# Six of eight blocks of a down projection stream their moving columns, and write their sums, in interleaved orders

## The diff under test

`project_wide` takes an order of two numbers (a, c). With it, the 512 columns are seen as a pieces, each cut in runs of c adjacent columns; the matmul takes the first run of every piece, then the second run of every piece, and so on. The same view is put on the moving operand and on the PSUM bank, so each sum lands where it did before. Blocks 1 to 6 of the down projection get the orders (2, 2), (2, 8), (2, 32), (8, 8), (32, 2) and (2, 128). Blocks 0 and 7, the matmuls of 256 columns and every other caller stay as they were.

```diff
+COLUMN_ORDERS = {1: (2, 2), 2: (2, 8), 3: (2, 32), 4: (8, 8), 5: (32, 2), 6: (2, 128)}
...
-            def project_wide(name, k, rhs, ready=None):
+            def project_wide(name, k, rhs, ready=None, order=None):
 
                 ps = claim(name)
                 hi, lo = rhs
+
+                def columns(wide):
+
+                    return wide.rearrange("p (a b c) -> p b a c", a=order[0], c=order[1]) if order else wide
+
                 for i in range(k):
                     chunk = at["chunk"]
                     w_hi, w_lo = take()
                     if ready:
                         ready(i)
                     if i % 2 == 0:
-                        give_back(mm(ps[:, 0:2 * T], w_hi, both(hi[:, i, :], lo[:, i, :]), i == 0), chunk)
+                        give_back(mm(columns(ps[:, 0:2 * T]), w_hi, columns(both(hi[:, i, :], lo[:, i, :])), i == 0), chunk)
                         ins = mm(ps[:, 0:T], w_lo, R(hi[:, i, :]))
                     else:
                         give_back(mm(ps[:, 0:T], w_lo, R(hi[:, i, :])), chunk)
-                        ins = mm(ps[:, 0:2 * T], w_hi, both(hi[:, i, :], lo[:, i, :]), stop=i == k - 1)
+                        ins = mm(columns(ps[:, 0:2 * T]), w_hi, columns(both(hi[:, i, :], lo[:, i, :])), stop=i == k - 1)
                 done(ins, name)
...
             for m in range(KD):
-                project_wide(f"w2_{m}", KF, hidden_parts, (lambda i: pe.wait_ge(hidden_ready, i + 1)) if m == 0 else None)
+                project_wide(f"w2_{m}", KF, hidden_parts, (lambda i: pe.wait_ge(hidden_ready, i + 1)) if m == 0 else None,
+                             COLUMN_ORDERS.get(m))
```

## The computation

```python
def first_block(x, c, ...):
    ...
        u2 = rms_norm(h, norm2_g[layer]) * (1 + scale2) + shift2
        ff = jnp.square(jax.nn.relu(u2 @ mlp_w1[layer])) @ mlp_w2[layer]   # 1024 -> 4096 -> 1024
        h = h + gate2 * ff
    return h
```

## Baseline

| | before |
|---|---|
| median of 3 runs | 1048.1 us (1047.56 to 1050.31) |
| profiled execution, span | 1048.2 us |
| TensorE matmul busy | 1026.5 us (98%), 6894 matmuls |
| TensorE weight load busy | 933.6 us (89%) |
| VectorE busy | 804.9 us (77%) |
| ScalarE busy | 615.5 us (59%) |
| HBM read, written | 205.14 MB, 3.16 MB |

### Profiler output for the unedited kernel

How to read it: one execution, slowest core, us unless ns; L and a number is a source line. 1 busy time by engine, 2 the same in 40 slices (tenths; PEclk the granted TensorE clock), 3 DMA queues, 4 the chain that set the end, 5 groups by cost and what they waited for, 6 DMA issues and landing times.

```text
span 1048.2 us, 18924 instructions
## 1 busy us (share of the span) xinstructions
PE 1026.5 (98%) x6894; PEld 933.6 (89%) x6894; DVE 804.9 (77%) x1478; ACT 615.5 (59%) x1145; POOL 49.0 (5%) x74
## 2 busy tenths in 40 slices
PE   6999999999999999999999999999999999999998
PEld 5998989998988888988888889899999998888887
DVE  6987988877988655498887868567777868888753
ACT  5478789445656445466564457695654466565532
POOL 1011100011100000000000010000000020000000
PEclk8999999999999999999999999999999999999999
DMA  9997755666866666566665555545444555666663
GB/s 363 397 352 279 244 196 172 202 223 216 311 206 185 191 190 186 173 196 188 191 191 186 180 178 162 160 146 163 135 121 142 162 161 184 195 185 192 189 186 116
DMA packets 58508, 209.46 MB, mean 200 GB/s; under 512 B 7056, under 2 KB 8464, under 8 KB 57913
## 3 DMA queue, kind: packets, MB, share of 16 engines
q1 hardware_dynamic: 52616, 185.24, 55.5%
q0 software_dynamic: 5808, 23.09, 6.3%
HBM read 205.14 MB, written 3.16 MB: 199 GB/s over the span
## 4 chain that ended last, share of the span: by engine, by line
PE 88%; DVE 7%; ACT 3%; DMA 1%; issue 1%; DVEq 0%; ACTq 0%; SPq 0%
PE bank L691 87%; DVE ring_rounded L1856 3%; ACT rounded_rounded L1406 1%; PE bank L1038 1%; DMA ring<-in_stream 1%; DMA x<-in_x_t 0%; DVE ada_ring L2175 0%; DVE ada_ring L1912 0%; DVE body L1893 0%; ACT u_rounded L1463 0%; DVE body L2084 0%; DVE body_rounded L1900 0%; ACT body L1565 0%; DVE kcat L1986 0%; DVE part L2408 0%
## 5 line engine op out<-in xcount | busy, mean ns | idle before, releaser
L691 PE MATMUL bank<-u_rounded,rounded_rounded 128*128 128x256 f32 (+1 forms) x2152 | 508.8, 329 | 3.8 <-DVE ring_rounded L1856 3.4
L1856 DVE TENSOR_TENSOR ring_rounded<-ring,rounded_rounded 128x1024 fp32r<-128x1024 f32 x326 | 396.9, 1225 | 121.7 <-ACT rounded_rounded L1406 109.4
L1406 ACT ACTIVATE rounded_rounded<-ring 128x1024 fp32r<-128x1024 f32 x326 | 342.0, 1054 | 110.6 <-PE bank L691 90.7
L691 PE MATMUL bank<-u_rounded,ring_rounded 128*128 128x256 f32 x1504 | 352.3, 282 | 0.0
L691 PEld LDWEIGHTS bank<-u_rounded,rounded_rounded 128*128 128x128 f32 x2152 | 334.8, 189 | 7.6 <-issue 4.2
L691 PE MATMUL bank<-body_rounded,rounded_rounded 128*128 128x256 f32 (+1 forms) x1296 | 322.3, 336 | 2.0 <-DVE body_rounded L2114 1.3
L691 PEld LDWEIGHTS bank<-u_rounded,ring_rounded 128*128 128x128 f32 x1504 | 284.4, 189 | 36.8
L691 PE MATMUL bank<-body_rounded,ring_rounded 128*128 128x256 f32 x952 | 217.5, 281 | 0.0
L691 PEld LDWEIGHTS bank<-body_rounded,rounded_rounded 128*128 128x128 f32 x1296 | 201.7, 189 | 4.1 <-DVE body_rounded L2114 1.7
L691 PEld LDWEIGHTS bank<-body_rounded,ring_rounded 128*128 128x128 f32 x952 | 179.1, 188 | 26.3
L1660 ACT ACTIVATE part<-bank 128x256 f32<-128x256 f32 x65 | 24.9, 383 | 79.2 <-PE bank L691 79.2
(11 more groups left out here) (269 smaller groups left out, 883.8 us busy)
## 6 DMA issues: line engine op xcount, KB each, us to landing
ring<-in_stream SPq DMA_DIRECT2D x328, 512.0 KB, 4.1
ada_ring<-in_ada POOLq DMA_DIRECT2D x32, 512.0 KB, 5.7
body<-in_ada SPq DMA_DIRECT2D x8, 512.0 KB, 8.5
ada_ring<-in_ada SPq DMA_DIRECT2D x6, 512.0 KB, 7.6
mem_parts_kept<-body_rounded POOLq DMA_DIRECT2D x2, 1024.0 KB, 5.7
body_rounded<-mem_parts_kept POOLq DMA_DIRECT2D x2, 1024.0 KB, 5.4
x<-in_x_t SPq DMA_DIRECT2D x2, 512.0 KB, 4.6
body<-in_mem_t SPq DMA_DIRECT2D x2, 512.0 KB, 6.2
```

The costliest lines, as they stand in the source:

```text
L691: return nc.tensor.matmul(out, lhs, rhs, start=start, stop=stop, skip_group_check=True)
L1406: a(R(slot_round(q)), slot_weights(n), ACT.Copy).then_inc(slot_rounded, 1)
L1856: v.tensor_tensor(R(w), w, R(slot_round(q)), ALU.subtract).then_inc(slot_split, 1)
```

## Expected

The prediction took TensorE to bound the kernel in the down projection. Its one term, 192 x 0 ns = 0 us, left the time at 1048.1 us, said as 1048.3 us with scatter, range 1046.0 to 1061.0.

## On the chip

The edit cost 1.1% of the run time.

The changed kernel takes 1059.59 us, median of 4 runs (1058.19 to 1061.41), against 1048.69 us (1047.56 to 1050.31) for the kernel before, also of 4 runs. The ratio is 1.0112, with a 95% interval of 1.0095 to 1.013: slower by about 1%. The two medians lie 10.9 us apart.

What follows compares the result with a forecast made beforehand.

Steps and rivals of the forecast that it cites:

- the likeliest case: Whole kernel: time unchanged within 0.3%, at 1048.3 us; chance 0.67.
- TensorE alone sets the time here: Down projection, about 347.4 to 436.6 us: TensorE busy end to end, so any matmul gain or loss reaches the end.
- a term of 192 x 0 ns: Wide matmuls of blocks 1 to 6, 67 us of the span: new orders walked at the same rate, 0 us.
- No sum meets one that is still on its way: Accumulating bank: a column's previous sum lies at least 256 columns back in each order, so no addition waits.
- The way to slower: Jumps between short runs cost rate: 64 matmuls at half rate, about 230 ns more each, 15 us, 1063 us; slower 0.28.
- the pairing: Read and write of wide matmuls: every run holds two or more adjacent floats, so both sides keep neighbours in pairs; rate unchanged.

## Review

### Why the prediction was right on the range and wrong on the likeliest case

**TensorE alone sets the time here, and a change of a matmul reaches the end one for one: right.** The stretch from first to last wide matmul of the down projection grew from 88.95 to 100.09 us, by 11.14 us, and the median by 10.9 us, from 1048.69 to 1059.59. TensorE stayed busy throughout at a granted clock of 1.00, the chain remained one piece of its matmul line, and the matmuls of 256 columns kept their mean, 281 and 285 ns.

**The 192 wide matmuls walk the new orders at the old rate, a term of 192 x 0 ns: wrong, and this is the step that failed.** They took about 10.8 us more. The term rested on every run holding two or more adjacent floats, so that both sides keep their neighbours in pairs. That was enough for the write and not for the read. With the order on the write alone the kernel took 1047.44 us, ratio 0.9996 (0.9984 to 1.0009); with the order on the read alone 1059.07 us, against 1047.25 us before, and a down projection of 100.08 us. The main cause of the slowdown, 9.6 of the 11 us, is that the read of the moving columns behaves as if it fetched aligned groups of four floats, 16 bytes, at 1.7 to 1.8 ns each in most orders, and an order that leaves a group half used and returns to it later pays for it twice. Plain order fetches 128 groups for 512 columns in 231 ns (two matmuls in 0.46 us); runs of two floats in 32 pieces fetch 256 in 430 ns. In further kernels runs of two floats in 4 to 128 pieces took 0.86 to 1.02 us for two matmuls, and runs of four in 32 pieces 0.45. Two reads settle that it is the group: swapping the two halves of each group, 256 runs of two floats but 128 fetches, took 0.47 us for two matmuls, while runs of four floats that start two floats late, 128 runs but 256 fetches, took 0.89.

The Trainium skill, Advanced Engine Details and Errata, section SBUF Cachelines, gives SBUF lines of 16 bytes, says that accesses to the same line go at full speed, and that at least two hits on a line absorb the latency. The size of the line agrees with these runs. That two hits are enough does not: each visit of the orders with runs of two has two, and two matmuls took up to 1.02 us instead of 0.46. In these runs a visit was free, or nearly so, only where it used all four floats, or where the next one took the other half of the same group; visits of three were not tried.

**No sum meets one that is still on its way: the outcome right, the reason wrong.** The prediction said that the same column's last sum lies at least 256 columns back in each order. For the two orders with more than two pieces it does not. In the order of 32 pieces column 240 is the 241st of the narrow matmul and the 31st of the wide one behind it, 46 columns apart. With these writes alone two wide matmuls still took 0.46 us, so 46 columns were far enough, and the interleaved writes were free. The Trainium skill, Advanced Engine Details and Errata, section PSUM Cachelines, says both that any non-contiguous pattern significantly slows a matmul and that every two consecutive elements should be contiguous. The run agrees with the second, for runs of two floats, and speaks against the first.

**The way to slower was named, and its size missed by two fifths.** It was a half rate in the 64 matmuls with runs of two floats, 230 ns each, 15 us in all and 1063 us. The half rate was nearly reached in the block of 32 pieces, 200 ns more for a matmul and 6.4 us in all, but only 100 ns and 3.2 us in the block of 2 pieces: 9.6 us for both. The other orders added about 1.2 us by the same reading. A rate was assumed from the length of the runs alone. With 2 pieces the read returns to a group one run after leaving it, and part of the second fetch may be saved; no run shows what decides this. It is luck that the time stayed inside the range, whose upper end of 1061.0 us lay under the prediction's own slower case of 1063: had the block of 2 pieces cost what 4 pieces did in another kernel, 0.91 us for two matmuls in place of 0.66, the time would have been about 4 us longer, near 1063.6 us by this estimate.

**The chances.** Within 0.3% got 0.67 and slower 0.28. The argument for an unchanged read rested on the pairing, and the rows behind it show wide matmuls in plain order only, none that reads short runs. An untested rate on the engine that bounds the stretch was worth more doubt than that.

### What to carry to other kernels

Where TensorE bounds a stretch, price the read of the moving operand in aligned groups of 16 bytes, not in columns or jumps. The 128 fetches for 512 rounded float32 columns take no longer than the plain stream, and each further one cost 1.5 to 1.8 ns here (0.8 ns with 2 pieces, 2.2 with 8). An interleaved order is nearly free when each visit to a group uses all four floats (two matmuls 0.45 to 0.53 us, 0.55 at worst, against 0.46), and costs 1.4 to 2.2 times the time when it uses two. The six orders were free on the write side, with runs of two floats or more (1047.44 against 1047.25 us), so an interleave that has to be somewhere belongs on the PSUM side.

### What the runs showed of the hardware

- Starting 512 columns two floats off the alignment of a group cost next to nothing when they were read in a row (0.47 us for two matmuls against 0.46), but nearly doubled the time of runs of four (0.89 us) and made runs of eight 1.4 times as long (0.65 us).
- Three things are open. With runs of two floats, 2 pieces took 0.66 us and 4 pieces 0.91, so a group seems to be kept over one other fetch in part of the cases, and hardly over three. And 8 pieces, 256 bytes apart, were slower than more or fewer: 1.02 us with runs of two and 0.55 with runs of four, where 16 pieces took 0.90 and 0.48. The step itself adds 13 to 15% there, by a mechanism that no run isolates. And orders that visit each group once still cost a little in the changed kernel, 0.01 to 0.03 us for two matmuls in the middle and 1.2 us in all, which the count of fetches does not explain.
- A read at twice the plain time leaves the granted clock at 1.00 and TensorE busy at 100% in the profile: only the distance between starts shows it.
